# First four slices pass by pass in smaller loads, A's keys and maps in banks of their own, and a new order, in a three-mixer decoder layer on eight cores

**Trace summary.** The page is one execution under the profiler, slowest core; times in us unless marked ns, Lnnn a source line. Parts: engine busy times, 40 slices in busy tenths (PEclk is TensorE's granted clock), DMA queues, the critical chain, the costliest instruction groups (busy, mean ns, idle before and its releaser), DMA issues.

```text
span 206.8 us, 3501 instructions; the slowest of 8 cores (202.8 to 206.8 us)
## 1 busy us (share of the span) xinstructions
PE 188.8 (91%) x1100; PEld 124.6 (60%) x1100; DVE 88.9 (43%) x179; ACT 69.7 (34%) x145; POOL 32.3 (16%) x53
## 2 busy tenths in 40 slices
PE   0699989999999999979999999996999989987893
PEld 0578766666766866346776744644545378872662
DVE  0367794477357763535341114752545410004301
ACT  4358702845224642352221155415311202201000
POOL 6100453573000130000000025810000000001000
PEclk9999999999999999999999999999599999999999
DMA  5999999999999305999479999999999996004922
GB/s 121 281 333 317 349 341 323 257 312 330 345 282 331 136 0 139 266 328 315 176 234 251 318 350 328 350 330 342 342 352 336 311 318 233 5 0 182 328 101 52
DMA packets 8114, 53.50 MB, mean 259 GB/s; under 512 B 928, under 2 KB 1184, under 8 KB 1952
## 3 DMA queue, kind: packets, MB, share of 16 engines
q1 hardware_dynamic: 7360, 50.39, 75.6%
q10 hardware_dynamic: 736, 2.88, 4.2%
HBM read 53.01 MB, written 0.26 MB: 258 GB/s over the span
## 4 chain that ended last, share of the span: by engine, by line
PE 70%; DMA 12%; DVE 6%; issue 4%; ACT 4%; SPq 1%; POOL 0%; DVEq 0%; ACTq 0%; POOLq 0%
PE PS L995 8%; PE PS L1051 8%; PE PS L1059 7%; DMA head<-xs_b 7%; PE PS L1202 7%; PE PS L1061 7%; PE PS L1060 7%; DMA ring<-wst 5%; PE PS L1067 4%; PE PS L1000 4%; PE PS L1004 3%; PE PS L1172 2%; DVE head L737 2%; PE PS L1034 2%; PE PS L1014 2%
## 5 line engine op out<-in xcount | busy, mean ns | idle before, releaser
L1059 PE MATMUL PS<-kv_hi,hT_hi 128*128 128x512 f32 x64 | 26.6, 416 | 7.0 <-DVE kv_lo L722 7.0
L1060 PE MATMUL PS<-kv_lo,hT_hi 128*128 128x512 f32 x64 | 26.0, 406 | 0.0
L1051 PE MATMUL PS<-ring,ho 128*64 128x512 f32 x96 | 24.5, 636 | 1.5 <-DMA ring<-wst 1.5
L1061 PE MATMUL PS<-kv_hi,hT_lo 128*128 128x512 f32 x64 | 25.8, 403 | 0.0
L653 ACT ACTIVATE Pr<-Pr,st 128x512 f32<-128x512 f32 x12 | 8.7, 723 | 36.4 <-DVE st L878 36.4
L468 POOL TENSOR_SCALAR st<-st 128x4 f32<-128x4 f32 (+3 forms) x12 | 3.8, 318 | 108.8 <-DVE st L790 54.4
L995 PE MATMUL PS<-ring,ho 128*64 128x256 f32 x160 | 19.2, 384 | 0.0
L1059 PEld LDWEIGHTS PS<-kv_hi,hT_hi 128*128 128x128 f32 x64 | 12.5, 195 | 10.6 <-issue 7.7
L995 PEld LDWEIGHTS PS<-ring,ho 128*64 128x64 f32 x160 | 10.7, 137 | 6.8 <-issue 2.3
L1202 PE MATMUL PS<-WT,xn_sb 128*128 128x256 f32 x64 | 14.1, 380 | 0.8 <-DVE WT L834 0.8
L1061 PEld LDWEIGHTS PS<-kv_hi,hT_lo 128*128 128x128 f32 x64 | 12.4, 194 | 3.1
(11 more groups left out here) (221 smaller groups left out, 297.1 us busy)
## 6 DMA issues: line engine op xcount, KB each, us to landing
ring<-wst SPq DMA_DIRECT2D x43, 1024.0 KB, 13.5
head<-xs_b SPq DMA_DIRECT2D x3, 1024.0 KB, 12.1
xn_sb<-xn ACTq DMA_DIRECT2D x2, 1024.0 KB, 15.1
misc_sb<-misc SPq DMA_DIRECT2D x1, 928.0 KB, 17.1
head<-xs_a SPq DMA_DIRECT2D x1, 512.0 KB, 6.8
late_sb<-late ACTq DMA_DIRECT2D x1, 384.0 KB, 11.0
head<-xh SPq DMA_DIRECT2D x1, 280.0 KB, 3.3
head<-swh SPq DMA_DIRECT2D x1, 256.0 KB, 3.4
```

Source lines behind the costliest of these rows:

```text
L1051: ins = pe.matmul(bank[rows_(n), :], ho[:, k, HALO:QH], w[:, o:o + BW], start=k == 0, stop=k == NK - 1)
L1059: pe.matmul(o, s[0], m[0], start=start, stop=False)
L1060: pe.matmul(o, s[0], m[1], start=False, stop=False)
L1061: return pe.matmul(o, s[1], m[0], start=False, stop=stop)
```

**Old kernel.**

| what | value |
|---|---|
| median of 3 runs | 210.56 us (209.26 to 210.67) |
| profiled execution, its own time | 208.38 us |
| span of its slowest core (of 202.8 to 206.8) | 206.8 us |
| PE busy (share of the span), matmuls | 188.8 us (91%), 1100 |
| PEld, DVE, ACT, POOL busy | 60%, 43%, 34%, 16% |
| chain that ended last, by engine | PE 70%, DMA 12%, DVE 6%, issue 4%, ACT 4% |
| moved by DMA | 53.5 MB, 259 GB/s on average |
| PE busy in 140 to 150 us, granted clock | 8.41 us, 0.69 |
| PE busy in 0 to 10 us, granted clock | 3.00 us, 1.00 |

**Reference program.**

```python
h = rms_norm(x, norm_g[l]); z = h @ w_in[l]
aq, ak, av, ag, bq, bkv, bbg, bg, cu, cg, mg = jnp.split(z, split_at, axis=-1)
...   # A: keys ka and queries qa of 4 heads with 2 maps each, over all 512 tokens
sc = jnp.einsum('bhmqd,bhmkd->bhmqk', qb, k).astype(jnp.float32) * scale
p = jax.nn.softmax(jnp.where(mask, sc, NEG_INF), axis=-1)
w = p[:, :, 0] - lam * p[:, :, 1]
...   # B: k_cmp, k_slc and k_win from bkv, gates from bbg; C: pool_mixer(cu) * silu(cg)
merged = g[:, :, 0] * ya + g[:, :, 1] * yb + g[:, :, 2] * yc
x = x + merged @ w_out[l]
```

**Patch.** The first four sw slices come in a load each, and TensorE takes them pass by pass: four matmuls high by high, as soon as both high parts are there, then four with the tokens' low part, then four with the weights' low part. Thirteen matmuls of ones by ones are put ahead of TensorE's first work; for them GpSimd fills ones second. The transposed keys of A go to banks 0 to 3, one per 128 tokens, and each A score map and its fold to bank 0, 1, 2 or 3, so that none of them takes bank 7, nor A's maps bank 6. The lists STREAM and SCHEDULE have a new order.

```diff
-STREAM = """sw.0 sw.1 bq.0 bq.1 ag.0 cmp.0 ag.1 aq.0 aq.1 bg.0 ak.0 bg.1 cg.0 cg.1 mg0.0 mg0.1 ak.1 mg0.2 mg0.3 ph.0 ph.1 ph.2 ph.3 mg1.0
-    mg1.1 mg1.2 mg1.3 cu.0 cu.1 mg2.0 mg2.1 mg2.2 wb2.0 mg2.3 wb2.1 av.0 av.1 wb1.0 wb1.1 wb0.0 wb0.1 wo.0 wo.1 wo.2 wo.3""".split()
+STREAM = """sw.0 sw.1 bq.0 bq.1 ag.0 ag.1 aq.0 cmp.0 aq.1 bg.0 bg.1 cg.0 mg0.0 ak.0 cg.1 mg0.1 mg0.2 mg0.3 ph.0 ak.1 ph.1 ph.2 ph.3 mg1.0
+    mg1.1 mg1.2 mg1.3 cu.0 cu.1 mg2.0 mg2.1 mg2.2 wb2.0 wb2.1 mg2.3 av.0 av.1 wb1.0 wb1.1 wb0.0 wb0.1 wo.0 wo.1 wo.2 wo.3""".split()
...
-    x 0, split sw 0, x 1, split sw 1, x 2, split sw 2, kv sw 0, x 3, split sw 3, split sw 4, kv sw 1, kv sw 2, split sw 5, x 4, x 5, x 6, x 7,
-    ssum 0, ssq 0, ssq 1, ssum 1, kv sw 3, kv sw 4, kv sw 5, split sw 6, ownh, consts, own bq.0, sums, kv sw 6, split sw 7, osum, own bq.1,
-    kv sw 7, qs bq, qn bq, kd sw 0, ks sw 0, kd sw 1, kd sw 2, rdiag, bbg, own ag.0, kd sw 3, ks sw 1, qtr bq, ks sw 2, own ag.1, ks sw 3,
-    kn sw 0, own aq.0, qtd bq, drain bbg, kn sw 1, split cmp 0, ktr sw 0, gates, ktd sw 0, kn sw 2, own aq.1, split cmp 1, qs aq, drain ag,
-    cmp 0, kn sw 3, split cmp 2, split cmp 3, own bg.0, ktr sw 1, split ak 0, cmp 1, ktd sw 1, split ak 1, qn aq, cmp 2, sc 4, rrow, gate ag,
-    mx 4, own bg.1, split ak 2, qtr aq, cmp 3, qtd aq, sc 5, ps 4, drain bg, own cg.0, pt 4, mx 5, sc 6, cmpd 0, cmpd 1, kv ak 0, ptd 4,
-    gate bg, kv ak 1, ps 5, pt 5, own cg.1, own mg0.0, mx 6, ptd 5, ps 6, pt 6, xb 0, drain cg, kv ak 2, split ak 3, sc 7, ptd 6, split ak 4,
-    mx 7, own mg0.1, xb 1, gtr bg, own mg0.2, sc 8, ps 7, gate cg, split ak 5, pt 7, ptd 7, own mg0.3, mx 8, pv 0, sc 9, own ph.0, drain mg0,
-    split ak 6, ps 8, mx 9, pt 8, ptd 8, kv ak 3, ps 9, sc 10, pt 9, own ph.1, kv ak 4, mx 10, split ak 7, sc 11, mx 11, kv ak 5, ps 10,
-    own ph.2, pt 10, ptd 9, own ph.3, ps 11, late, pt 11, ptd 10, kv ak 6, ptd 11, kv ak 7, drain ph, htr, own mg1.0, own mg1.1, drain pv0,
-    kd ak 0, ks ak 0, kd ak 1, phi2, pv 1, own mg1.2, ks ak 1, kd ak 2, kn ak 0, kctr, own mg1.3, kd ak 3, drain mg1, ks ak 2, ks ak 3,
-    ktr ak 0, kn ak 1, ktd ak 0, csc, kn ak 2, ktr ak 1, ktd ak 1, cps, drain pv1, xn, kn ak 3, own cu.0, ktr ak 2, ktd ak 2, own cu.1, cpt,
-    ktr ak 3, drain cu, ktd ak 3, pool, drain pool, pv 2, gtr cg, sc 0, drain pv2, cw, mx 0, drain cw, own mg2.0, ps 0, sc 1, pt 0, own mg2.1,
-    sc 2, mx 1, ptd 0, ps 1, mx 2, pt 1, own mg2.2, ps 2, ptd 1, sc 3, pt 2, own wb2.0, ptd 2, own mg2.3, own wb2.1, mx 3, ps 3, pt 3,
-    drain mg2, ptd 3, wx 0, wx 1, wxd 0, wx 2, wx 3, wx 4, merge 2, wxd 1, wxd 2, wxd 3, wx 5, wx 6, wxd 4, wxd 5, wxd 6, wx 7, wxd 7,
-    own av.0, own av.1, oas, oan, own wb1.0, own wb1.1, otr, otd, own wb0.0, merge 1, own wb0.1, merge0 0, mtr 0, merge0 1, own wo.0, mtr 1,
-    own wo.1, own wo.2, final 0, own wo.3, final 1
+    x 0, split sw 0, x 1, split sw 1, x 2, split sw 2, split sw 3, kv sw 0, kv sw 1, split sw 4, x 3, x 4, x 5, split sw 5, split sw 6, x 6,
+    x 7, split sw 7, kv sw 2, kv sw 3, kv sw 4, ssq 0, kv sw 5, ssum 0, ssum 1, ownh, own bq.0, ssq 1, osum, consts, own bq.1, sums, kv sw 6,
+    kv sw 7, qs bq, kd sw 0, kd sw 1, qn bq, ks sw 0, kd sw 2, ks sw 1, bbg, kd sw 3, own ag.0, rdiag, own ag.1, kn sw 0, qtr bq, own aq.0,
+    drain bbg, ks sw 2, own aq.1, kn sw 1, ks sw 3, ktr sw 0, own bg.0, qtd bq, split cmp 0, kn sw 2, drain ag, split cmp 1, kn sw 3,
+    ktr sw 1, ktd sw 0, gate ag, cmp 0, ktd sw 1, split cmp 2, qs aq, qn aq, sc 4, split cmp 3, rrow, cmp 1, mx 4, gates, qtr aq, own bg.1,
+    cmp 2, ps 4, drain bg, sc 5, qtd aq, split ak 0, cmp 3, own cg.0, own mg0.0, sc 6, kv ak 0, split ak 1, split ak 2, mx 5, cmpd 0, pt 4,
+    split ak 3, gate bg, own cg.1, cmpd 1, ptd 4, xb 0, gtr bg, kv ak 1, mx 6, sc 7, ps 5, pt 5, own mg0.1, ptd 5, ps 6, sc 8, own mg0.2,
+    pt 6, mx 7, ptd 6, drain cg, ps 7, mx 8, xb 1, own mg0.3, pt 7, split ak 4, ptd 7, kv ak 2, sc 9, kv ak 3, kv ak 4, sc 10, mx 9, ps 8,
+    ps 9, split ak 5, pt 8, split ak 6, pv 0, own ph.0, own ph.1, own ph.2, pt 9, gate cg, drain mg0, drain pv0, split ak 7, sc 11, mx 10,
+    ptd 8, kv ak 5, mx 11, kv ak 6, ps 10, ps 11, ptd 9, pt 10, own ph.3, ptd 10, pt 11, kv ak 7, ptd 11, drain ph, kd ak 0, kd ak 1, htr,
+    own mg1.0, ks ak 0, phi2, own mg1.1, xn, ks ak 1, kd ak 2, kn ak 0, kn ak 1, kd ak 3, late, pv 1, own mg1.2, kctr, ks ak 2, own mg1.3,
+    kn ak 2, ktr ak 0, ks ak 3, drain mg1, drain pv1, csc, ktd ak 0, ktr ak 1, kn ak 3, own cu.0, ktr ak 2, ktd ak 1, cps, own cu.1, ktr ak 3,
+    ktd ak 2, drain cu, ktd ak 3, cpt, pool, drain pool, pv 2, sc 0, drain pv2, gtr cg, sc 1, sc 2, mx 0, sc 3, ps 0, cw, pt 0, mx 1,
+    own mg2.0, ps 1, own mg2.1, drain cw, mx 2, mx 3, own mg2.2, pt 1, own wb2.0, ps 2, ps 3, own wb2.1, ptd 0, pt 2, pt 3, ptd 1, ptd 2,
+    own mg2.3, ptd 3, wx 0, drain mg2, wx 1, wxd 0, wx 2, wxd 1, wx 3, wx 4, wxd 2, wx 5, wxd 3, wx 6, merge 2, wx 7, wxd 4, wxd 5, wxd 6,
+    wxd 7, own av.0, own av.1, oas, own wb1.0, own wb1.1, oan, merge 1, otr, otd, own wb0.0, own wb0.1, merge0 0, mtr 0, merge0 1, own wo.0,
+    mtr 1, own wo.1, final 0, own wo.2, final 1, own wo.3
...
-    UNIT = 512
+    UNIT, BY_PASS = 512, 4
...
-    tr_jobs = [s for s in steps if s[0] in TR_KINDS]
+
+    tr_jobs = [s for s in steps if s[0] in TR_KINDS and s[:2] != ("ktr", "ak") and not (s[0] == "pt" and s[1] < AH)]
...
-        PARTS = [(0, 1), (1, 2), (2, 4), (4, 6), (6, 8)]
+        PARTS = [(0, 1), (1, 2), (2, 3), (3, 4), (4, 6), (6, 8)]
...
+        def map_bank(a):
+
+            return PS[:, a if a < AH else B_SC, :]
+
+        def wait_pt_made(eng, job):
+            if job[1] < AH:
+                eng.wait_ge(fold_made, [j[1] for j in pt_jobs if j[1] < AH].index(job[1]) + 1)
+            else:
+                wait_tr_made(eng, job)
...
-                    sp.dma_start(xs[:, k:e, :, :].rearrange("p k c t -> p (k c t)"), xs_a if i == 1 else xs_b[i - 2]).then_inc(x_in[i], 16)
+                    sp.dma_start(xs[:, k:e, :, :].rearrange("p k c t -> p (k c t)"), xs_a[i - 1] if i <= 3 else xs_b[i - 4]).then_inc(x_in[i], 16)
...
             pool.memset(warm[:, :], 0.0).then_inc(pool_first, 1)
+            pool.memset(ones[:, :], 1.0).then_inc(pool_first, 1)
+            pool.wait_ge(pool_first, 2)
             link(pool.memset(half_pow[:, :], -0.5))
-            link(pool.memset(ones[:, :], 1.0))
...
-                        act.activation(KA_hi[:, :, t * P:(t + 1) * P], tr_bank.rearrange("p (b s) -> p b s", b=AH), ACT.Copy).then_inc(tr_hi, 1)
+                        act.wait_ge(ak_tr, t + 1)
+                        act.activation(KA_hi[:, :, t * P:(t + 1) * P], PS[:, t, :].rearrange("p (b s) -> p b s", b=AH), ACT.Copy).then_inc(ak_hi, 1)
                     else:
+                        wait_tr_made(act, job)
...
                     if a == "ak":
+                        dve.wait_ge(ak_hi, t + 1)
                         sl = slice(t * P, (t + 1) * P)
-                        free_tr(low(KA_lo[:, :, sl], tr_bank.rearrange("p (b s) -> p b s", b=AH), KA_hi[:, :, sl]))
+                        low(KA_lo[:, :, sl], PS[:, t, :].rearrange("p (b s) -> p b s", b=AH), KA_hi[:, :, sl]).then_inc(ak_free, 1)
                     else:
...
-                    wait_tr_made(dve, ("pt", a))
+                    wait_pt_made(dve, ("pt", a))
                     if a == 0:
                         wait_made(dve, "pv1")
-                    free_tr(dve.tensor_tensor(WT[:, :, a, :], tr_bank[:, 0:NT * Q].rearrange("p (k q) -> p k q", k=NT), bc(rt, [P, NT, Q]), ALU.mult))
+                    dve.tensor_tensor(WT[:, :, a, :], map_bank(a)[:, 0:NT * Q].rearrange("p (k q) -> p k q", k=NT), bc(rt, [P, NT, Q]),
+                                      ALU.mult).then_inc(fold_done, 1)
...
                     if n >= 2:
-                        wait_tr_made(dve, pt_jobs[n - 2])
+                        wait_pt_made(dve, pt_jobs[n - 2])
                     elif n == 0:
                         wait_tr_made(dve, ("rrow", 0))
-                    dve.tensor_tensor(Pr[:, n % 2, :], PS[:, B_SC, :], mask[:, :], ALU.add).then_inc(masked, 1)
+                    dve.tensor_tensor(Pr[:, n % 2, :], map_bank(a), mask[:, :], ALU.add).then_inc(masked, 1)
...
         def _(pe):
+            pe.wait_ge(pool_first, 2)
+            for _ in range(13):
+
+                pe.matmul(tr_bank[:, 0:P], ones[:, :], ones[:, :], start=True, stop=True)
             pe.wait_ge(pool_consts, 1)
...
                 elif kind == "kv":
                     k = step[2]
                     u = unit(a, k)
+                    if a == "sw" and k < BY_PASS:
+
+                        pe.wait_ge(hT_hi_done, k + 1)
+                        pe.wait_ge(hi_done, u + 1)
+                        for sides in ((hT_hi, kv_hi), (hT_lo, kv_hi), (hT_hi, kv_lo)):
+                            if sides[0] is hT_lo:
+                                pe.wait_ge(hT_lo_done, k + 1)
+                            elif sides[1] is kv_lo:
```

(53 more changed lines are left out.)

**Predicted.** TensorE was taken to bound the kernel, busy 188.8 of 206.8 us, so gains come only from waits and lower-clock stretches. Head 1, bank 1.4 and clock 1.5 sum to 3.9 off 210.56: 206.7 us, range 203.3 to 210.6.

**Effect.** Change in run time: +2.1%.

| what | before | after |
|---|---|---|
| median | 210.62 us (209.26 to 210.80, 4 runs) | 214.30 us (213.71 to 224.49, 4 runs) |
| ratio | | 1.021, 95% interval 1.014 to 1.028 |
| profiled execution, its own time | 208.38 us | 213.71 us |
| span of its slowest core | 206.8 us | 212.2 us |
| PE busy | 188.8 us | 193.8 us |

The 224.49 is a run that was disturbed on one half of the chip; the ratio leaves it and one other out. The kernel is slower beyond the noise; whether by more or less than 2% the interval leaves open.

The account below looks back on a forecast made before the run.

Parts of the forecast that it names:

- The new order of the ring: Loads in the reordered lists: may add or remove a load wait of about a microsecond; not in the summed gain.
- The transposition bank: Last transposition of A's keys: its 1.4 us wait until T is copied out of bank 7 goes; gain 1.4 us.
- The clock behind it: After that wait, 140 to 150 us: about 3 us lost at lower clock; shorter pause may recover half, 1.5 us.
- The head: First slices on TensorE: earlier start at full clock, partly lost to waits before slices 1 and 3; gain 0.6 to 1.3, say 1.
- The way to the other side: Head pauses lower the clock, costing some 3 us; fall at 144 stays: about 212.5 us; slower by over 1%: 0.08.

**Why the prediction was wrong.**

The prediction was 206.7 us (203.3 to 210.6) for a kernel that takes 214.3 us.

**The main cause.** The new order issues the 384 KB of C's weights at 127.8 us instead of 107.7, and in ScalarE's queue behind the 2 MB of xn (the input for the step wx) and 0.25 MB more; they land in 21.3 us (11.0 before), and TensorE waits 8.5 us for them on the slowest core and 6.1 us or more on every core, after which it works at half clock for about 8 us. With that one load issued where the kernel before has it, the kernel took 203.41 us, 10.9 less; with it issued at 126.3 us but ahead of xn, 203.87 us; and with the load put behind xn, and nothing else changed, the kernel before went from 211.12 to 224.09 us. So the cause is shown from both sides.

**The step that failed.** "The new order of the ring may add or remove a load wait of about a microsecond": the one term for the order was mis-sized, and it looked at the ring only. The order also moves the loads that ScalarE issues; the step late, which issues C's weights, stands after xn in the new list and before it in the old, which the diff shows. 8.0 us of wait and 3.2 us of clock lay there. The sum had no row for how long a load takes behind another in its queue; the row of C's weights in the kernel before (384 KB, 11.0 us, issued at 107.7, read at 142.3) would have begun it: landed at 118.7, it had 23.6 us to spare. A list in which it is issued 20 us later uses up most of that, and xn and xr in front of it the rest: at the 305 to 327 GB/s that all queues together moved there, 2.25 MB are an estimated 7 us if nothing else moves, and about double beside the ring.

**The transposition bank: as forecast.** Banks of their own for A's keys were to end a wait of 1.4 us, in which the last transposition of A's keys stood until ScalarE had copied T, B's compressed map, out of the one bank for transpositions. That wait is gone on all cores, in the kernel after and in every variant with the banks. With the load issued early again, 0.5 us (for U, C's scaled input) and 0.3 us (for T) are waited near there instead, before 0.2 (for U).

**The clock behind it: as forecast once the load is early, hidden in the kernel after.** It was forecast that a shorter pause may keep the clock up there, for a gain of 1.5 us, half of what the fall cost. With the load issued early again, and nothing else moved, the granted clock from 138 to 160 us was 1.00 on all eight cores (before: 0.84 on the slowest core, 0.92 on one other, 1.00 on six). Before, the 1.4 us wait stood on all eight cores and the clock fell on two, so the term had something to give back on those two only; one core with full clock there took 206.3 us, the slowest 206.8. In the kernel after, the 8.5 us of standing brought it down to between 0.69 and 0.77 on all eight. The Trainium skill has the same two levels, under "TensorE: Matmul & The Clock Gate", in "What's actually happening": an idle array is passed half of the pulses, 1.2 GHz, and a busy one 2.4 GHz. The trace agrees: the same 512-column matmul at 0.43 us behind the wait and at 0.23 us from 157 us on.

**The head: no gain of 1 us.** It was forecast that TensorE, going pass by pass, starts on slice 0 at 5.8 us instead of 7.0 and at full clock, and gives a part of that back in waits ahead of slices 1 and 3. The start at 5.8 us did not come: the thirteen products of ones are 26 instructions for TensorE, run on the slowest core from 1.44 to 6.92 us, at about 0.21 us each, and hold the engine while slice 0 is ready (ScalarE had kv_hi at 5.97). On one core of the kernel with the load issued early again they ended at 6.10, and TensorE then waited until 6.56 for GpSimd's constants, so that wait, which the forecast left out too, is the next holder. The clock was up by then, as forecast: the first pass of slice 0 takes 0.25 us a matmul, the second 0.235. The wait ahead of slice 1 was 0.5 instead of 1.5 because slice 0 started late, and that ahead of slice 3 0.4 (0.7 to 1.3 on the other cores), forecast 0.7. In the sum slice 4 began at 19.54 us instead of 19.95; over the eight cores it began at 19.0 to 19.5, before at 19.65 to 20.65, so up to there 0.8 us was gained in the medians. Then osum, the sum over the core's own tokens, which the new order puts ahead of the last two slices, waits 1.8 us for GpSimd, where before 0.8 was waited for VectorE's sums; the forecast had no term for it. On two of eight cores, the slowest ones, the clock fell behind it (0.80 from 28 to 45 us; the others 0.90 or 1.00; before, two cores 0.90 and six 1.00), and the piece behind slice 7 began 3.2 us later than before (41.09 against 37.87 us on the slowest cores). On the five cores whose clock stayed up it began at 37.5 to 37.8, before at 37.3 to 38.1 on the six of full clock: what was gained in front is gone there too. Putting slice 6 ahead of osum as well removed that wait and put 1.9 us in front of the next own piece; the kernel took 202.49 against 203.41 us, and the intervals overlap.

**The way to the other side.** The strongest way to a loss was given as 212.5 us, with the clock falling in the head and staying low at 144 (its own terms, 210.56 + 3 - 1.4, give 212.2). The clock did fall at both places, but behind other waits: the one for GpSimd's sums, not those ahead of slices 1 and 3, and the one for the load. Its time was near by other causes.

**What else came.** With the load issued early the change is worth more than the 3.9 us of the sum: 7.7 us in the medians (203.41 against 211.12). Between two cores of full clock the span went from 204.9 to 199.4 us, all of it between 38 us and the start of wx: TensorE's idle time there fell from 5.3 to 2.1 us (the wait for T, a ring wait of 1.6 that became 0.8, waits for WT of 0.8 and 0.4 that went, as A's maps now stand in four banks). The other 2.3 us are shorter busy time, and what shortened it was not isolated. The cores of the kernel before differ among themselves by waits for the ring: wx began at 163.5 to 164.4 us on the three that waited 0.6 us or less for it, and at 165.7 to 167.6 on the five that waited 1.5 us or more; with the load issued early it began at 159.2 to 160.5 us on the seven cores of full clock. So on the slowest cores a part of the gain is these waits, which the forecast put at a microsecond either way.

**What to carry to other kernels.**

When a change reorders a list that issues loads too, write down for each load its issue, what is ahead of it in its own queue, its landing and its first reader, before and after; a small load that is wanted soon goes ahead of a large one that is wanted late, and one swap was worth 10.4 us here. A wait of TensorE costs its own length and can cost half clock behind it as well, 8.0 and 3.2 us in this case. Warm-up work that ends after the first real operand is there takes back part of what it buys: here it ended at 6.92 us on the slowest core, with the operand there at 5.97. When an own step is moved ahead, look at what its operands wait for on the other engines too: osum, put ahead of two slices, stood 1.8 us for GpSimd.

**What the runs showed of the hardware that was not expected.**

A load waits for those ahead of it in its own queue far more than it waits for the other queue's. At nearly the same time and with the ring's 1 MB items in flight, the same 384 KB took 21.3 us behind 2.25 MB of its own queue (18.9 to 21.3 over the cores), 21.7 with the same order of the two in the kernel before, and 7.1 us at its head (6.1 to 7.6). The Trainium skill, under "DMA: Bandwidth & Descriptors", in "Queues, rings and completion order", has it that each DMA engine consumes the descriptors of one ring in ring order and takes turns between the rows it has work for; these three times agree with both halves.

Equal waits don't bring the clock down equally. The wait for osum was between 1.1 and 2.0 us on all eight cores of the kernel after, and the clock fell to 0.80 over 28 to 45 us on two of them and to 0.90 on a third; the other five stayed at 1.00, core 5 with 1.9 us of wait among them. The slowest of the eight cores sets the time, so such a fall on one core costs the whole kernel: with the load issued early seven cores took 198.3 to 199.7 us, and the one whose clock fell 202.0.
